# Splitting the fp32 products of the compression into three fp32r products, keys before values

**Profile.** One profiled execution on the slowest core, in us unless ns is written; L12 is line 12 of the kernel. 1 busy time (PEld: TensorE's weight loads), 2 busy tenths in 40 slices (PEclk: granted clock), 3 DMA queues, 4 the chain that ended last, 5 costly groups with the idle time before them and its releaser, 6 DMA issues. The chain is left out here.

```text
span 1755.1 us, 37259 instructions
## 1 busy us (share of the span) xinstructions
PE 1592.0 (91%) x13470; PEld 1318.9 (75%) x13470; DVE 913.7 (52%) x1741; ACT 746.8 (43%) x1504; POOL 190.0 (11%) x396
## 2 busy tenths in 40 slices
PE   6999989999999999899999999978767777999897
PEld 6999756556556655569999999966555557999897
DVE  5775134443434444364677744323555654777732
ACT  5675233453344334353454533223454544544522
POOL 1331001021101201100000000031211100000000
PEclk7999969999989999979999999966999887999999
DMA  7444331321331332145555757463443513555650
GB/s 176 146 144 154 125 103 40 96 84 40 88 89 51 79 90 70 55 107 145 145 144 144 184 133 172 136 200 108 147 139 120 166 48 97 148 150 151 167 132 31
DMA packets 283163, 208.13 MB, mean 119 GB/s; under 512 B 29103, under 2 KB 274895, under 8 KB 282592
## 3 DMA queue, kind: packets, MB, share of 16 engines
q1 hardware_dynamic: 273750, 174.22, 35.7%
q0 software_dynamic: 9248, 31.80, 5.9%
q10 hardware_dynamic: 42, 0.44, 0.1%
HBM read 183.57 MB, written 22.85 MB: 118 GB/s over the span
## 5 line engine op out<-in xcount | busy, mean ns | idle before, releaser
L621 PE MATMUL psum<-h_rounded,weights_low 128*128 128x320 f32 x1248 | 391.4, 314 | 0.0
L623 PE MATMUL psum<-h_rounded,weights_high 128*128 128x320 f32 x1248 | 386.7, 310 | 0.0
L622 PE MATMUL psum<-weighted_x_low,weights_high 128*128 128x320 f32 x864 | 266.3, 308 | 0.0
L1082 PE MATMUL psum<-sbuf_resident 128*128 128x504 f32 x512 | 251.8, 607 | 0.0
L621 PEld LDWEIGHTS psum<-h_rounded,weights_low 128*128 128x128 f32 x1248 | 235.1, 188 | 3.0 <-DVE weighted_x_low L488 0.5
L623 PEld LDWEIGHTS psum<-h_rounded,weights_high 128*128 128x128 f32 x1248 | 234.7, 188 | 0.0
L597 DVE TENSOR_TENSOR weights_low<-sbuf_resident,weights_high 128x2048 fp32r<-128x2048 f32 x90 | 205.7, 2287 | 50.9 <-ACT weights_high L582 50.9
L582 ACT CAST weights_high<-sbuf_resident 128x2048 fp32r<-128x2048 f32 x90 | 169.9, 1893 | 91.7 <-PE psum L623 69.7
L622 PEld LDWEIGHTS psum<-weighted_x_low,weights_high 128*128 128x128 f32 x864 | 165.3, 191 | 0.2
L1115 ACT COPY sbuf_resident<-psum 64x256 f32<-64x256 f32 x256 | 93.8, 366 | 135.5 <-PE psum L1075 132.9
L696 DVE SCALAR_TENSOR_TENSOR sbuf_stages<-sbuf_stages,sbuf_resident 128x344 f32<-128x344 f32 (+1 forms) x184 | 105.5, 574 | 56.4 <-ACT sbuf_stages L678 52.6
(11 more groups left out here) (429 smaller groups left out, 2795.5 us busy)
## 6 DMA issues: line engine op xcount, KB each, us to landing
sbuf_resident<-in_ffn_w_up_dram SPq DMA_DIRECT2D x88, 512.0 KB, 5.0
sbuf_resident<-in_gdn_w_in_dram SPq DMA_DIRECT2D x48, 512.0 KB, 4.6
sbuf_resident<-in_ffn_w_down_dram SPq DMA_DIRECT2D x32, 704.0 KB, 6.0
sbuf_resident<-in_cache_nsa_kv_dram SPq DMA_DIRECT2D x256, 64.0 KB
sbuf_stages<-in_state_gdn_s_dram POOLq DMA_DIRECT2D x16, 512.0 KB, 5.7
out_gdn_s_sample_dram<-sbuf_stages SPq DMA_DIRECT2D x16, 512.0 KB, 3.7
sbuf_resident<-in_gdn_w_out_dram SPq DMA_DIRECT2D x16, 512.0 KB, 5.5
sbuf_stages<-in_cache_nsa_kv_dram POOLq DMA_DIRECT2D x64, 128.0 KB, 3.4
```

The lines of the kernel that those rows point to most:

```text
L621: pe.matmul(out, w_lo, x_hi_tile, start=first, stop=False)
L622: pe.matmul(out, w_hi, x_lo_tile, start=False, stop=False)
L623: return pe.matmul(out, w_hi, x_hi_tile, start=False, stop=last)
L1082: last = pe.matmul(psum[:, H_BANK[t], 0:4 * NC2], w1[:, v, 8 * half + m, t * P:(t + 1) * P], blocks, start=(m == 0 and half == 0), stop=(m ...
```

**Old kernel.**

| of the kernel before | value |
|---|---|
| median of three executions | 1764.48 us |
| the profiled execution, its own time | 1756.73 us |
| span of that execution in the trace | 1755.1 us |
| TensorE matmul busy in the span | 1592.0 us (91%) |
| VectorE, ScalarE, GpSimd busy | 913.7, 746.8, 190.0 us |
| first and last product of `hidden_part` (line 1082) start at | 263.1, 734.9 us |
| these products: records, busy | 512, 251.8 us |
| copy out of PSUM of a quarter of a turned tile (line 1115, 64x256) | 366 ns |
| a cast to fp32r of 128x320 on ScalarE (line 1674) | 445 ns |

**Computes.**

```python
def compress_blocks(kv, pe, w1, w2):      # once for the keys, once for the values
    sub = kv[:, :n_sub * CMP_STRIDE].reshape(b, n_sub, CMP_STRIDE, g, dh)
    pe = pe.reshape(2, CMP_STRIDE, 1, dh)
    w1 = w1.reshape(2, CMP_STRIDE, dh, CMP_HIDDEN)
    first = jnp.einsum('bnsgd,sdh->bngh', sub + pe[0], w1[0])
    second = jnp.einsum('bnsgd,sdh->bngh', sub + pe[1], w1[1])
    hid = jax.nn.silu(first[:, :-1] + second[:, 1:])
    return hid @ w2
```

**Change tried.** Each `hidden_part` product becomes three fp32r products: high weights by high rows, and the two cross products with the low parts. ScalarE, after each copy, casts the turned tile to fp32r (`turned_high`); GpSimd subtracts to make `turned_low`, in place of the tile. The weights are split likewise by GpSimd (`split_w1`): `w1_low` stands where the keys' weights were and `w1_high` where the values' were, so that the values' weights are loaded anew in the fourth turn and split between the fourth and the fifth turn; all four key units are run first, then the four value units. Tiles of turned rows are two instead of three. The copy out of PSUM writes the columns in another order, so that the 504 columns lie side by side; the order is undone in `hidden_silu`. The bias products move from the end of the gates' stage to behind the twelfth of the sixteen `spread` products.

```diff
@@ pe_gates
-            for j in range(VH):
+            for j in range(12):
+                spread(j)
+            pe_bias_products(pe)
+            for j in range(12, VH):
                 spread(j)
...
-            pe_bias_products(pe)
@@ buffers
-            pool=steps("core_pool", ["kmask", "s0g0", "s0g1", "spread0", "spread1"], lag=True))
+            pool=steps("core_pool", ["lo0", "lo1", "kmask"] + [f"lo{m}" for m in range(2, 7)] + ["s0g0", "s0g1", "lo7", "spread0", "spread1"], lag=True))
+        w1_low, w1_high = (rounded(name, space.take(16, CHID, off=at + x * 16 * CHID)) for x, name in ((0, "w1_low"), (1, "w1_high")))
-        TURNED = 3
+        TURNED = 2
+        turned_low = [rounded(f"turned_low{x}", turned[x]) for x in range(TURNED)]
@@ sp_compress
+            def load_w1_values(m):
+                sp.wait_ge(C["pe"].sem, C["pe"].count(f"u{m}", 3))
+                rows = ins["nsa_cmp_w1"][0, 1].rearrange("s d h -> (s d) h").rearrange("(a c p) h -> c p a h", p=P, a=2)
+                sp.dma_start(w1[:, 0].rearrange("p (a c) h -> p c a h", a=2)[:, m], rows[m]).then_inc(w1_values_in[m], 16)
@@ hidden_part
-                pe.wait_ge(C["act"].sem, C["act"].count(f"c{m}", u))
-            blocks = turned[m % TURNED].rearrange("p (x n) -> p x n", x=8)[:, :, half:half + NCMP]
-            last = pe.matmul(psum[:, H_BANK[t], 0:4 * NC2], w1[:, v, 8 * half + m, t * P:(t + 1) * P], blocks,
-                             start=(m == 0 and half == 0), stop=(m == 7 and half == 1))
+                pe.wait_ge(w1_split, 8 * v + m + 1)
+                pe.wait_ge(S5["pool"].sem, S5["pool"].count(f"lo{m}", u))
+            out, c, cols = psum[:, H_BANK[t], 0:4 * NC2], 8 * half + m, slice(t * P, (t + 1) * P)
+            low, high = (x[m % TURNED][:, 8 * half:8 * half + 4 * NC2] for x in (turned_low, turned_high))
+            last = three_products(pe, out, w1_high[:, c, cols], w1_low[:, c, cols], high, low, m == 0 and half == 0, m == 7 and half == 1)
@@ copy_turned_rows
-                    src = psum[64 * g2:64 * g2 + DH, T_BANK, 256 * s2:256 * (s2 + 1)].rearrange("p (a b) -> p a b", a=2)
-                    dst = turned[m % TURNED][64 * s2:64 * s2 + DH].rearrange("p (a g b) -> p a g b", a=2, g=2)[:, :, g2, :]
+                    src = psum[64 * g2:64 * g2 + DH, T_BANK, 256 * s2:256 * (s2 + 1)].rearrange("p (x n) -> p n x", x=4)
+                    dst = turned[m % TURNED][64 * s2:64 * s2 + DH].rearrange("p (n g x) -> p n g x", g=2, x=4)[:, :, g2, :]
                     last = act.copy(dst, src)
             last.then_inc(C["act"].sem, C["act"].step(f"c{m}"))
+            act.wait_ge(C["act"].sem, C["act"].count(f"c{m}", u))
+            act.copy(turned_high[m % TURNED], turned[m % TURNED]).then_inc(C["act"].sem, C["act"].step(f"r{m}"))
@@ pe_core, act_core and pool_core
-            with pe.Fori(0, QKH // 2) as g:
-                for v in range(2):
-                    pe_core_pair(pe, 2 * g + v, v)
+            for v in range(2):
+                with pe.Fori(0, 4) as g:
+                    pe_core_pair(pe, g + 4 * v, v)
@@ pool
+        def split_w1(pool, v):
+            part = lambda ap, m: ap.rearrange("p (a c) h -> p c a h", a=2)[:, m]
+            for m in range(8):
+                if v:
+                    pool.wait_ge(w1_values_in[m], 16)
+                pool.tensor_copy(part(w1_high, m), part(w1[:, 0], m)).then_inc(w1_rounded, 1)
+                pool.wait_ge(w1_rounded, 8 * v + m + 1)
+                pool.tensor_tensor(part(w1_low, m), part(w1[:, 0], m), part(w1_high, m), ALU.subtract).then_inc(w1_split, 1)
+            def low_rows(m):
+                pool.wait_ge(C["act"].sem, C["act"].count(f"r{m}", i))
+                pool.tensor_tensor(turned_low[m % TURNED], turned[m % TURNED], turned_high[m % TURNED], ALU.subtract).then_inc(
+                    pool_steps.sem, pool_steps.step(f"lo{m}"))
```

More of the change, by code:

```diff
@@ L982, in build @@
         at += 16 * KV_DIM
-        TURNED = 3
+        TURNED = 2
         turned = [space.take(4 * P, off=at + x * 4 * P) for x in range(TURNED)]
+        turned_low = [rounded(f"turned_low{x}", turned[x]) for x in range(TURNED)]
         at += TURNED * 4 * P
+        turned_high = [rounded(f"turned_high{x}", space.take(4 * P, off=o)) for x, o in ((0, at), (1, where["spare"][0] + 768))]
+        at += 4 * P
         cmp_hid = [space.take(4 * NC2, off=xpg_at), space.take(4 * NC2, off=at)]
@@ L995, in build @@
         kv_sub = ins["cache_nsa_kv"].rearrange("l g (n s) c j d -> (l g) n s (c j d)", s=STRIDE)
-        w1_in = sem("w1_in")
+        w1_in, w1_rounded, w1_split = sem("w1_in"), sem("w1_rounded"), sem("w1_split")
+        w1_values_in = [sem(f"w1_values_in{m}") for m in range(8)]
         cmp_out = [sem("compressed_keys_stored"), sem("compressed_values_stored")]
@@ L1001, in build @@
             pe=steps("cmp_pe", ["t0", "t1", "u0"] + [x for m in range(2, 8) for x in (f"t{m}", f"u{m - 1}")] + ["h0", "u7", "o"], lag=True),
-            act=steps("cmp_act", [f"c{m}" for m in range(8)] + ["h0", "h1", "s"], loop=True))
+            act=steps("cmp_act", [f"{x}{m}" for m in range(8) for x in "cr"] + ["h0", "h1", "s"], loop=True))
         H_BANK, T_BANK = (5, 6), 7
@@ L1021, in store_pair @@
             def store_pair(g, v):
-                i = 2 * g + v
+                i = g + 4 * v
                 for h in range(2):
@@ L1031, in store_pair, with next_raw @@
                     sp.dma_start(cv_dram[:, bass.ds(2 * g, 2), :], cv_stage).then_inc(cmp_out[1], 16)
-            def next_raw(g, v):
-                for x in range(2):
-                    load_raw(g + v, 1 - v, x, taken=C["pe"].count(f"t{4 * x + 3}", 2 * g + v))
+            def next_raw(g, v, x, i):
+                load_raw(g, v, x, taken=C["pe"].count(f"t{4 * x + 3}", i))
+            def load_w1_values(m):
+                sp.wait_ge(C["pe"].sem, C["pe"].count(f"u{m}", 3))
+                rows = ins["nsa_cmp_w1"][0, 1].rearrange("s d h -> (s d) h").rearrange("(a c p) h -> c p a h", p=P, a=2)
+                sp.dma_start(w1[:, 0].rearrange("p (a c) h -> p c a h", a=2)[:, m], rows[m]).then_inc(w1_values_in[m], 16)
             new = outs["gdn_s_sample"].rearrange("l b h k v -> (l h) k b v")
@@ L1040, in sp_compress @@
                 load_raw(0, 0, x)
-            with sp.Fori(0, UNITS_CMP // 2 - 1) as g:
-                for v in range(2):
-                    next_raw(g, v)
+            for v in range(2):
+                with sp.Fori(0, 3) as g:
+                    for x in range(2):
+                        next_raw(g + 1, v, x, g + 4 * v)
                     store_pair(g, v)
-            next_raw(UNITS_CMP // 2 - 1, 0)
-            store_pair(UNITS_CMP // 2 - 1, 0)
-            store_pair(UNITS_CMP // 2 - 1, 1)
+                if v == 0:
+                    next_raw(0, 1, 0, 3)
+                    for m in range(8):
+                        load_w1_values(m)
+                store_pair(3, v)
+                if v == 0:
+                    next_raw(0, 1, 1, 3)
             sp.wait_ge(C["pe"].sem, C["pe"].count("o", UNITS_CMP - 1))
@@ L1088, in hidden_part, with group_at @@
                     last.then_inc(C["pe"].sem, C["pe"].step("h0"))
+        def group_at(g):
+            return (4 * (g % 2) + 2 * (g // 2)) * NCMP
         def compressed_rows(pe, u, v):
@@ L1097, in compressed_rows @@
                             last = pe.matmul(psum[64 * e:64 * e + DH, T_BANK, x * NC2:(x + 1) * NC2], w2_cmp[:, t, :],
-                                             cmp_hid[t][:, g * NC2:(g + 1) * NC2], start=(t == 0), stop=(t == 1))
+                                             cmp_hid[t][:, group_at(g):group_at(g) + NC2], start=(t == 0), stop=(t == 1))
             else:
@@ L1102, in compressed_rows @@
                         for b in range(2):
-                            c0 = g * NC2 + b * NCMP
+                            c0 = group_at(g) + b * NCMP
                             last = pe.matmul(psum[64 * b:64 * b + NCMP, T_BANK, g * DH:(g + 1) * DH], cmp_hid[t][:, c0:c0 + NCMP],
@@ L1109, in copy_turned_rows @@
             act.wait_ge(C["pe"].sem, C["pe"].count(f"t{m}", u))
-            act.wait_ge(C["pe"].sem, C["pe"].count(f"u{m - 3}", u) if m >= 3 else C["pe"].count(f"u{(6, 7, 5)[m]}", u - 1))
+            act.wait_ge(C["pe"].sem, C["pe"].count(f"u{m - 2}", u) if m >= 2 else C["pe"].count(f"u{m + 6}", u - 1))
             for s2 in range(2):
                 for g2 in range(2):
-                    src = psum[64 * g2:64 * g2 + DH, T_BANK, 256 * s2:256 * (s2 + 1)].rearrange("p (a b) -> p a b", a=2)
-                    dst = turned[m % TURNED][64 * s2:64 * s2 + DH].rearrange("p (a g b) -> p a g b", a=2, g=2)[:, :, g2, :]
+                    src = psum[64 * g2:64 * g2 + DH, T_BANK, 256 * s2:256 * (s2 + 1)].rearrange("p (x n) -> p n x", x=4)
+                    dst = turned[m % TURNED][64 * s2:64 * s2 + DH].rearrange("p (n g x) -> p n g x", g=2, x=4)[:, :, g2, :]
                     last = act.copy(dst, src)
```

(39 more changed lines are left out.)

**Effect.** Change in run time: +0.63%.

| | before | after |
|---|---|---|
| median | 1763.15 us (12 runs) | 1774.03 us (12 runs) |
| ratio to before | 1 | 1.0063, 95% interval 1.0035 to 1.009 |
| span of the profiled execution | 1755.1 us | 1771.8 us |
| core, from the first pair's first product to the next stage's first | 256.89 to 745.74: 488.9 us | 256.28 to 754.66: 498.4 us |

The changed kernel is 0.6% slower, about 11 us by the medians. The core takes 498.4 - 488.9 = 9.5 us more, in one profiled execution of each; 8.0 of them lie in the last pair, which with the way to the next stage takes 72.9 instead of 64.9 us. The rest of the profiled spans' difference lies in later stages, which the change does not touch: from the next stage's first product to the end the two executions differ by 1017.1 - 1009.4 = 7.7 us.

What follows compares the result with a forecast made beforehand. It took TensorE to set the core's pace, busy 53 of a pair's 59 us. Terms: 1764.5 - 12 (shorter products) + 8 (bias products) + 4 (weight split), about 1765 us, range 1735 to 1788.

Steps and rivals of the forecast that it cites:

- The gain of a fill: In the core's compression products, three fp32r products replace one fp32 product: up to 0.2 us saved each, 49 us over 256.
- most of it would be lost behind copy, cast and subtraction: In the core, turned tiles need a cast (about 0.6 us) and GpSimd's subtraction (1.03 us) after ScalarE's copy, delaying products.
- 2 us behind: By a pair's ninth compression product, the pair is 2 us behind instead of 1.6 us ahead.
- again about 1 us: At a pair's ninth compression product: a further delay of about 1 us, after about 1.5 and 2 us earlier.
- Little gain in the fills of the small levels: In eight compression products of a pair, weight loads already wait for VectorE's results, so shorter products gain little.
- A gain of 1 to 2 us a pair, about 12 in all: In the core, what remains after the delays: 1 to 2 us saved a pair, about 12 us in all.
- The bias products were to cost 8 us: Before the core, moved ahead of the last spreads onto the path: 6.2 us plus perhaps 2 us until weights land.
- ran while VectorE set up the core: Before the change, the 6.2 us of bias products overlapped VectorE's set-up of the core; TensorE still waited 2.5 us afterwards.
- The split between the fourth and fifth pair: Splitting the values' weights, sixteen GpSimd operations of about 1 us, holds back the fifth pair by about 4 us.
- The path to slower that the forecast named: In the core, copy, cast and subtraction delay later compression products too; a pair gains nothing, about 1780 us; slower 0.35.

**Why the prediction was right about the time, and which of its steps were not.**

The forecast was 1765 us, no change, within 1735 to 1788; measured were 1774.03 us against 1763.15. The main cause of the loss is GpSimd's program order. The subtraction that makes the low part of a pair's third turned tile stands behind the loads of the pair's state, which wait until the pair before has stored its own. TensorE waits for that subtraction in every pair, at the ninth of the pair's 32 products of the compression (the fills): 23.3 us in eight pairs. With that one subtraction placed ahead of the loads, and nothing else changed, the kernel took 1742.77 us: 31 us less than the changed kernel and 19 us less than the kernel before.

- **The gain of a fill was right.** It was put at up to 0.2 us (0.86 us against three products of 0.22; scaled from 145 ns for 320 columns it is 0.23). In the trace three fp32r products of 504 columns take 3 x 0.23 = 0.69 us at full clock; the fp32 fills, four in 3.55 us with one latency inside, about 0.85, an estimate. That is some 0.16 us a fill, 41 us over 256 fills.
- **That most of it would be lost behind copy, cast and subtraction was right, with one term mis-sized.** By the ninth fill a pair was to be 2 us behind. In the fourth pair the first, fifth and ninth fill start 2.5, 2.0 and 5.0 us later after the pair's start than before; with the one subtraction moved it is 2.5, 2.7 and 2.7 us. The step that failed is the ninth fill's "again about 1 us": it counted the subtraction's 1.03 us and left out what stands ahead of it in GpSimd's queue, the state loads: 1.8 us to issue them in each pair, 12.7 us of waiting for stores in six pairs, and in the last pair a gap of 4.5 us without a named cause. Without any subtraction of rows, with the casts kept, the kernel took 1729.34 us; TensorE then waited 3.3 us for casts and 16.1 us for copies, against 44.0 us for subtractions and 8.2 us for copies in the changed kernel. The subtraction was the expensive link.
- **TensorE's clock has no term in the forecast.** Behind the six long waits of 2.5 to 7.3 us the steps from the ninth to the eleventh fill take 4.9 to 5.9 us, behind the two of 0.4 and 0.7 us they take 3.6 us; the granted clock in them is 0.50 to 0.66 in the six pairs and 1.00 in the two. At the lower level of 1.2 GHz the products start 0.42 us apart instead of 0.23. With the subtraction moved the same steps take 3.6 us at 1.00 in every pair: 11.6 us less in all, beside the shorter waits.
- **Little gain in the fills of the small levels was wrong.** Shorter fills were to gain little in the eight fills laid between the small steps of the delta rule, since weight loads there already waited for VectorE. But the time from step to step fell, for example from 457.51 to 459.10 before to 529.57 to 531.01 after: 1.59 to 1.44 us, nearly the whole gain of a fill. The weight loads behind these fills waited 13.0 us instead of 24.6 between 300 and 560 us.
- **A gain of 1 to 2 us a pair, about 12 in all, failed.** Measured against the kernel with only the order of the units changed (1749.03 us), the rest of the change loses 25 us. With the one subtraction moved (1742.77 us) it gains 6 us, but the intervals of the two runs overlap.
- **The bias products were to cost 8 us and cost none**: the core's first product stood at 256.89 us before and 256.28 after. The step that failed is "ran while VectorE set up the core". In the trace before, VectorE begins that set-up at 251.56 us, after 5.64 us of waiting for TensorE to close the stage, which it does behind the bias products. With them moved forward the set-up begins at 248.56.
- **The split between the fourth and fifth pair** was put at 4 us. Its wait was 8.2 us, but with the split and the reload left out the time was 1775.4 us, not less: other waits of that pair came up in its place.
- **A gain was overlooked**: keys first, then values, halves the loop body, and alone it brought the kernel to 1749.03 us, 13 us below before. So the forecast's sum came out near the time by luck: an overlooked gain stood against losses that it had put too low, and not all of its terms held.

The path to slower that the forecast named, the chain of copy, cast and subtraction holding back later fills, is what happened in part: later fills were held back by the subtraction, but by its place in GpSimd's queue and not by the length of the chain. What stays open is how the core's 24.3 us divide when the one subtraction moves: the ninth fill's waits fell by 19.7 us and the slow steps behind them by 11.6, so that some 7 us were lost again elsewhere, 2.3 us of them in new waits of TensorE for which the trace names no cause. The granted clock of the whole core was 0.97 before, 0.92 in the changed kernel, 0.94 with the one subtraction moved, 0.97 without the subtractions, and 0.99 with the order alone.

**What to carry to other kernels.**

Before a job is given to an engine that is idle, read what stands ahead of it in that engine's program order: GpSimd was busy 11% of the span, but one of its waits, harmless as long as only a prefetch hung on it, became TensorE's wait as soon as a product needed the next instruction. Put work that the critical engine needs ahead of loads that wait for stores. When a change bundles a reordering of loops with other work, price the reordering alone: here it was worth 13 us and hid half of the loss.

**What the runs showed of the hardware that was not expected.**

GpSimd and VectorE slow each other, and not all of VectorE's instructions suffer. The groups of the core: first of the kernel with the order alone changed, then of the changed kernel, up to 738 us (the one of 32x192 has two inputs in SBUF; the instruction of line 1473, shown for the changed kernel alone, reads PSUM):

```profile
L1400 DVE TENSOR_TENSOR sbuf_resident<-sbuf_stages 32x192 f32<-32x192 f32 x32 | 11.2, 349 | 0.6
...
L1363 DVE TENSOR_SCALAR sbuf_stages<-sbuf_stages,sbuf_resident 16x640 f32<-16x640 f32 x16 | 8.7, 542 | 5.7 <-PE psum L1278 5.7
```

```profile
L1473 DVE TENSOR_TENSOR sbuf_stages<-sbuf_stages,psum 128x256 f32<-128x256 f32 x48 | 20.2, 422 | 12.0 <-PE psum L1242 5.7 <-PE psum L1234 5.5
L1420 DVE TENSOR_TENSOR sbuf_resident<-sbuf_stages 32x192 f32<-32x192 f32 x32 | 19.1, 596 | 0.6
L1383 DVE TENSOR_SCALAR sbuf_stages<-sbuf_stages,sbuf_resident 16x640 f32<-16x640 f32 x14 | 17.1, 1218 | 2.8 <-PE psum L1298 2.6
```

The instruction with two SBUF tensors went from 349 to 596 ns, the scaling of 16x640 from 542 to 1218 ns, while the instruction with a PSUM input stayed at 422 (421 before). With GpSimd's subtractions of rows left out they were back at 350 and 598 ns. GpSimd's own 64x512 product went from 1031 to 1161 ns, and back to 1031 without the subtractions. The Trainium skill, GPSIMD Engine Reference, section Specifications, says that GpSimd's SBUF interfaces are shared with VectorE and contend with instructions that have two SBUF inputs or run in a two-port mode; this trace agrees, with 349 to 596 ns for the former.

The second is the price of a loop's body: with two pairs in it TensorE waited 3.1 to 3.4 us at the start of each new turn, and with one pair it did not, while 45 instead of 81 packets of instructions were fetched. The profile puts the waits down to a copy of ScalarE (line 1318) that runs just ahead of them, but the program does not ask for that one: the copy that it does ask for (line 1310) had ended 8 us before the start at 498.76. That the waits are fetches of instructions is argued from the packets, not shown. The Trainium skill, Runtime: NRT & Kernel Launch, section Instruction fetch mechanics, says that a branch to a place outside the fetched window waits for a fetch; the run with the shorter body, 13 us faster and without these waits, agrees with it.
